# The convolution's normalisation inside the routing stage instead of a stage of its own

## The edit

`conv_norm` is removed. Its arithmetic is done in `route` for each tile of 128 tokens, as further tasks in the lists: the mean of tile i, centring of tile i - 1, the variance of tile i - 2 and so on, with the output projection of tile i - 6. `w_out` is loaded in eight pieces at the start of `route`, into buffers that the stage uses later, and split in steps 0 to 5. The turning of the experts' biases moves into `plan`. The ranks move to the bank of the logits, to make room for the mean and the variance. TensorE's and GpSimd's lists are unrolled and no longer loop.

```diff
         self.eng.wait_ge(self.sem, self.base + self.n)
 
 
+def unrolled(eng, n, tasks):
+
+
+
+    for i in range(n + max(lag for lag, task in tasks)):
+        for lag, task in tasks:
+            if lag <= i < n + lag:
+                task(i - lag, (i - lag) % 2, (i - lag) // 2)
...
-            conv_norm(k)
-            if stop == "conv_norm":
-                return k
             route(k)
...
-def conv_norm(k):
-
-
-    nc, a = k.nc, k.a
-    SPAN = 512
...
+        gain = sb("gain", [P, CC])
+        shift = sb("shift", [P, CC])
+        side = two("side", [P, CC, P])
+        sig = two("sig", [P, CC, P])
+        deviation = two("deviation", [P, P])
...
-        rk_ps = ctx.enter_context(nc.psum_tensor("route_rk_ps", [P, 512], F32))
-
+        mv_ps = ctx.enter_context(nc.psum_tensor("route_mv_ps", [P, 512], F32))
+
...
+        W_STEPS = [[0], [1], [2], [3], [4, 5], [6, 7]]
+
+        b_low = slice(2 * EXPERTS, 3 * EXPERTS)
+        b_raw = x_t[0]
+        w_raw = h2 + hn + h2b + [hnT[:, :, :].rearrange("p k t -> p (k t)"), x_t[1]]
...
+                        sp.wait_ge(bias_split, 1)
+                    if isinstance(t, int) and t == 1:
+                        sp.wait_ge(w_low_odd, KD // 2)
+                    wait(sp, ss_ready, t - 1)
                     sp.dma_start(x_t[par][:, :], x[ds(t * P, P), :]).then_inc(x_loaded[par], 16)
...
-                pipeline(sp, TILES, [(3, store_h2), (1, store_hn), (0, load)])
+                pipeline(sp, TILES, [(9, store_h2), (7, store_hn), (5, load)])
-                pipeline(pool, TILES, [(0, scatter)])
+                def weight_low(t, par, m):
+                    for kk in weights_at(t):
+                        if kk % 2 == 1:
+                            pool.wait_ge(w_high_ready, kk + 1)
+                            pool.tensor_tensor(w_low[:, kk, :], w_raw[kk][:, :],
+                                               w_high[:, kk, :].bitcast(F32), ALU.subtract).then_inc(w_low_odd, 1)
+
+                def shift_rows(t, par, m):
+                    pool.wait_ge(sigmoid_ready, t + 1)
+                    for c in range(CC):
+                        ins = pool.tensor_scalar(z(t, c), z(t, c), gain[:, c:c + 1], shift[:, c:c + 1],
+                                                 ALU.mult, ALU.add)
+                    ins.then_inc(shifted, 1)
+
+                pool.wait_ge(ln_loaded, 32)
+                unrolled(pool, TILES, [(4, shift_rows), (9, scatter), (0, weight_low)])
...
-                    if isinstance(t, int) and t == 1:
-                        act.wait_ge(small_loaded, 96)
-                        nc.scalar.activation(b_parts[:, :], b_raw[:, :], ACT.Copy).then_inc(bias_high, 1)
                     wait(act, proj_ready, t - 1)
+                    act.wait_ge(swished, t + 1)
                     for (where, column), slices in sources:
                         nc.scalar.activation(mixed_high[par][:, slices, :], where[:, :, ds(t * P + column, P)],
                                              ACT.Copy).then_inc(mixed_high_ready, 1)
@@ -1264,7 +1156,7 @@
-                    nc.scalar.activation(squares[:, :], h2[par][:, :], ACT.Square, accum_out=ss[par][:, :]) \
+                    nc.scalar.activation(x_t[par][:, :], h2[par][:, :], ACT.Square, accum_out=ss[par][:, :]) \
-                pipeline(act, TILES, [(3, copy_gates), (2, copy_turned), (0, split_high), (1, square),
-                                      (2, exponentials)])
+                def square_conv(t, par, m):
+                    act.wait_ge(centred, t + 1)
+
+                    wait(act, var_ready, t - 1)
+                    nc.scalar.activation(side[par][:, :, :], z(t), ACT.Square).then_inc(squared, 1)
+
+                def root_conv(t, par, m):
+                    act.wait_ge(var_ready, t + 1)
+
+                    if isinstance(t, int):
+                        act.wait_ge(mean_ready, min(t + 3, TILES))
+                    else:
+                        act.wait_ge(mean_ready, t + 3)
+                    wait(act, scaled, t - 1)
+                    nc.scalar.activation(deviation[par][:, :], mv_ps[:, P:2 * P], ACT.Sqrt, scale=1.0 / CONV,
+                                         bias=k.eps[:, 1:2]).then_inc(deviation_ready, 1)
+
+                def sigmoid_conv(t, par, m):
+                    act.wait_ge(scaled, t + 1)
+                    wait(act, swished, t - 1)
+                    if isinstance(t, int) and t == 0:
+                        act.wait_ge(ln_loaded, 32)
+                    for c in range(CC):
+                        ins = nc.scalar.activation(sig[par][:, c, :], z(t, c), ACT.Sigmoid, scale=gain[:, c:c + 1],
+                                                   bias=shift[:, c:c + 1])
+                    ins.then_inc(sigmoid_ready, 1)
+
+                def weight_high(t, par, m):
+                    if isinstance(t, int) and t == 2:
+                        act.wait_ge(b_loaded, 48)
+                        nc.scalar.activation(b_parts[:, :], b_raw[0:3 * EXPERTS, :], ACT.Copy).then_inc(bias_high, 1)
+                    for kk in weights_at(t):
+                        act.wait_ge(w_loaded[kk], 32 if kk < GROUP else 16)
+                        nc.scalar.activation(w_high[:, kk, :], w_raw[kk][:, :], ACT.Copy) \
+                          .then_inc(w_high_ready, 1)
+
+                pipeline(act, TILES, [(9, copy_gates), (3, root_conv), (8, copy_turned), (6, split_high), (7, square),
+                                      (8, exponentials), (1, square_conv), (4, sigmoid_conv), (0, weight_high)])
...
                     pe.wait_ge(mixed_low_ready, 2 * t + 2)
+                    if t == 0:
+                        pe.wait_ge(w_low_even, KD // 2)
+                        pe.wait_ge(w_low_odd, KD // 2)
...
                     wait(pe, gateT_ready, t)
+                    wait(pe, rank_taken, t)
...
+                    nc.tensor.matmul(lg_ps[:, 2 * P:2 * P + EXPERTS], before[:, :], chosen[par][:, :], start=True, stop=True)
+                    nc.tensor.matmul(lg_ps[:, 2 * P + EXPERTS:2 * P + 2 * EXPERTS], ones[:, :], chosen[par][:, :],
...
-                pipeline(pe, TILES, [(0, project_left), (2, ranks), (1, turn), (2, biases), (0, project_right),
-                                     (1, router)])
+                def mean(t, par, m):
+
+                    wait(pe, centred, t)
+                    for c in range(CC):
+                        mm = nc.tensor.matmul(mv_ps[:, 0:P], ones[:, :], z(t, c), start=c == 0, stop=c == CC - 1)
+                    mm.then_inc(mean_ready, 1)
+
+                def variance(t, par, m):
+                    pe.wait_ge(squared, t + 1)
+
+                    pe.wait_ge(centred, min(t + 2, TILES))
+                    wait(pe, deviation_ready, t)
+                    for c in range(CC):
+                        mm = nc.tensor.matmul(mv_ps[:, P:2 * P], ones[:, :], side[par][:, c, :], start=c == 0,
+                                              stop=c == CC - 1)
+                    mm.then_inc(var_ready, 1)
+
+                unrolled(pe, TILES, [(6, project_left), (8, ranks), (7, turn), (8, biases), (2, variance), (0, mean),
+                                     (6, project_right), (7, router)])
...
-                    if isinstance(t, int) and t == 1:
-                        dve.wait_ge(bias_high, 1)
-                        low = slice(2 * EXPERTS, 3 * EXPERTS)
-                        nc.vector.tensor_tensor(b_parts[low, :], b_raw[low, :], b_parts[low, :].bitcast(F32),
-                                                ALU.subtract).then_inc(bias_split, 1)
...
-                    put.after(nc.vector.tensor_tensor(rank_all[:, :], rk_ps[:, 0:EXPERTS], k.count[:, :], ALU.add))
-                    nc.vector.tensor_tensor(k.count[:, :], rk_ps[:, EXPERTS:2 * EXPERTS], k.count[:, :], ALU.add) \
+
+                    dve.wait_ge(gateT_ready, t + 1)
+                    put.after(nc.vector.tensor_tensor(rank_all[:, :], lg_ps[:, 2 * P:2 * P + EXPERTS], k.count[:, :], ALU.add))
+                    nc.vector.tensor_tensor(k.count[:, :], lg_ps[:, 2 * P + EXPERTS:2 * P + 2 * EXPERTS], k.count[:, :], ALU.add) \
                       .then_inc(rank_taken, 1)
-                pipeline(dve, TILES, [(3, put_rows), (3, add_biases), (0, split_low), (1, residual), (2, pick_top),
-                                      (1, norm_rows), (2, weigh_top)])
+                def centre(t, par, m):
+                    dve.wait_ge(mean_ready, t + 1)
+
+                    wait(dve, deviation_ready, t - 1)
+                    nc.vector.scalar_tensor_tensor(out=z(t), in0=spread(mv_ps[:, 0:P]), scalar=-1.0 / CONV, in1=z(t),
+                                                   op0=ALU.mult, op1=ALU.add).then_inc(centred, 1)
+
+                def scale_conv(t, par, m):
+                    dve.wait_ge(deviation_ready, t + 1)
+                    nc.vector.reciprocal(deviation[par][:, :], deviation[par][:, :]).then_inc(inverted, 1)
```

(131 more changed lines are left out.)

1 line of the change is left out of this document (removed).

## The program it belongs to

```python
def conv_group(u, dw_w, dw_b, ln_g, ln_b):
    ...
    hc = layer_norm(hc, ln_g, ln_b)
    return jax.nn.silu(hc)

def reference(...):
    ...
        attn = windowed_attention(q, k, v, attn_sink[l])
        conv = conv_group(u, dw_w[l], dw_b[l], conv_ln_g[l], conv_ln_b[l])
        h = h + jnp.concatenate([attn, conv], axis=-1) @ w_out[l]
        h = h + moe(rms_norm(h, norm2_g[l]), router_w[l], router_b[l], w_gate_up[l],
                    b_gate_up[l], w_down[l], b_down[l])
```

## Where the time went without the edit

| What | us |
|---|---|
| time, median of 3 runs (3619.5 to 3626.33) | 3624.44 |
| the profiled execution's own time | 3617.39 |
| its span in the trace | 3615.8 |
| TensorE busy, whole span | 3456.6 (96%) |
| VectorE busy | 2279.0 (63%) |
| ScalarE busy | 1544.4 (43%) |
| GpSimd busy | 828.0 (23%) |
| TensorE busy in the 61 us from 739 to 800 (in `conv_norm`), granted clock 0.81 | 30.89 |
| one VectorE pass over 128x2048 in `conv_norm` (L1072, L1078, L1083) | 2.29 |
| one VectorE reciprocal of 128x512 (L1077) | 3.35 |
| the four sigmoids of 128x512 of one span on ScalarE (L1045) | 2.93 |
| the squares of 128x2048 of one span on ScalarE (L1040) | 1.91 |

### Its profile

One profiled execution on the slowest core, in us unless ns is written; L12 is line 12 of the kernel. 1 busy time (PEld: TensorE's weight loads), 2 busy tenths in 40 slices (PEclk: granted clock), 3 DMA queues, 4 the chain that ended last, 5 costly groups with the idle time before them and its releaser, 6 DMA issues.

```text
span 3615.8 us, 61501 instructions
## 1 busy us (share of the span) xinstructions
PE 3456.6 (96%) x22082; PEld 3045.9 (84%) x22082; DVE 2279.0 (63%) x3011; ACT 1544.4 (43%) x2161; POOL 828.0 (23%) x772
## 2 busy tenths in 40 slices
PE   7999989949985999999999999999999999999998
PEld 5777766627865999999999999999999999999997
DVE  2299987755654555555555566666666676676675
ACT  2222246653432333334444444444445445454554
POOL 0000032331221222222222222321221222222322
PEclk8999999979987999999999999999999999999999
DMA  3000000022224555555556656666667777667666
GB/s 113 24 18 24 1 25 0 0 53 97 102 90 133 153 163 175 174 171 172 173 176 177 179 174 186 194 213 213 205 216 218 217 225 222 217 219 231 217 214 198
DMA packets 385224, 539.62 MB, mean 149 GB/s; under 512 B 22242, under 2 KB 288483, under 8 KB 385092
## 3 DMA queue, kind: packets, MB, share of 16 engines
q1 hardware_dynamic: 356372, 454.56, 38.2%
q0 software_dynamic: 25712, 82.50, 10.0%
q10 hardware_dynamic: 3040, 1.14, 0.1%
HBM read 478.74 MB, written 59.38 MB: 149 GB/s over the span
## 4 chain that ended last, share of the span: by engine, by line
PE 68%; DMA 0%; DVE 0%; issue 0%; ACTq 0%; ACT 0%; POOLq 0%
PE experts_gu_ps L1885 14%; PE experts_gu_ps L1886 14%; PE experts_gu_ps L1884 14%; PE experts_dn_ps L1900 8%; PE experts_dn_ps L1898 8%; PE experts_dn_ps L1899 8%; PE experts_xt_ps L1863 2%; DMA experts_xs<-hn_rows,experts_index 0%; DMA experts_index<-slot_list 0%; DVE experts_wl L1932 0%; ACTq L1687 0%; DVE experts_xl L1940 0%; ACT experts_xh L1805 0%; POOLq L1600 0%; POOLq L1730 0%
## 5 line engine op out<-in xcount | busy, mean ns | idle before, releaser
L1884 PE MATMUL experts_gu_ps<-experts_xh,experts_wh 128*128 128x256 f32 (+12 forms) x4096 | 1185.2, 289 | 2.9 <-DVE experts_xl L1940 1.6
L1885 PE MATMUL experts_gu_ps<-experts_xl,experts_wh 128*128 128x256 f32 (+12 forms) x4096 | 1185.8, 289 | 0.0
L1886 PE MATMUL experts_gu_ps<-experts_xh,experts_wl 128*128 128x256 f32 (+12 forms) x4096 | 1185.0, 289 | 0.0
L1932 DVE TENSOR_TENSOR experts_wl<-experts_raw,experts_wh 128x2048 fp32r<-128x2048 f32 x388 | 1012.0, 2615 | 196.2 <-ACT experts_wh L1799 196.2
L1884 PEld LDWEIGHTS experts_gu_ps<-experts_xh,experts_wh 128*128 128x128 f32 x4096 | 779.3, 190 | 4.9 <-issue 3.7
L1885 PEld LDWEIGHTS experts_gu_ps<-experts_xl,experts_wh 128*128 128x128 f32 x4096 | 779.7, 190 | 1.2
L1886 PEld LDWEIGHTS experts_gu_ps<-experts_xh,experts_wl 128*128 128x128 f32 x4096 | 779.2, 190 | 0.2 <-issue 0.2
L1799 ACT ACTIVATE experts_wh<-experts_raw 128x2048 fp32r<-128x2048 f32 x388 | 740.3, 1908 | 12.2 <-DMA experts_raw<-in_w_gate_up 11.3
L1966 DVE TENSOR_SCALAR experts_g_act<-experts_gu_ps,bias_gu 128x256 f32<-128x256 f32 (+1 forms) x256 | 137.8, 538 | 630.7 <-PE experts_gu_ps L1886 630.7
L1898 PE MATMUL experts_dn_ps<-experts_wh,experts_ah 128*128 128x512 f32 x1232 | 491.4, 399 | 0.0
L1828 ACT ACTIVATE experts_sg<-experts_g_act 128x256 f32<-128x256 f32 (+1 forms) x256 | 118.3, 462 | 857.1 <-DVE experts_g_act L1966 857.1
(11 more groups left out here) (235 smaller groups left out, 3677.5 us busy)
## 6 DMA issues: line engine op xcount, KB each, us to landing
experts_raw<-in_w_gate_up SPq DMA_DIRECT2D x520, 512.0 KB, 4.6
experts_raw<-in_w_down SPq DMA_DIRECT2D x256, 512.0 KB, 4.7
project_x_rows<-in_x SPq DMA_DIRECT2D x16, 512.0 KB, 3.4
route_x_t<-in_x SPq DMA_DIRECT2D x16, 512.0 KB, 4.0
hn_rows<-route_hn SPq DMA_DIRECT2D x16, 512.0 KB, 2.8
out<-route_h2b SPq DMA_DIRECT2D x16, 512.0 KB, 2.7
project_w_in<-in_w_in SPq DMA_DIRECT2D x8, 896.0 KB, 12.0
conv_norm_w_raw<-in_w_out SPq DMA_DIRECT2D x2, 1024.0 KB, 10.2
```

The lines of the kernel that those rows point to most:

```text
L1884: nc.tensor.matmul(o, h[:, kk, at], xh[:, kk, 0:width], start=kk == 0, stop=False)
L1885: nc.tensor.matmul(o, h[:, kk, at], xl[:, kk, 0:width], start=False, stop=False)
L1886: mm = nc.tensor.matmul(o, lo[:, kk, at], xh[:, kk, 0:width], start=False, stop=kk == KD - 1)
L1932: nc.vector.tensor_tensor(wl[c % 3][:, ks, :], raw[(2 * c + part) % 3][:, :, :], wh[c % 3][:, ks, :].bitcast(F32), ALU.subtract) \
```

## A guess before measuring

The prediction took TensorE to limit the routing steps, with a half-idle 80 us stage removed before them. It summed 3624 - 47 (lead-in) + 23 (sums in full steps) = 3600 us, range 3584 to 3619.

## Measured

Change in run time: -0.68%.

| | us |
|---|---|
| kernel before, median of 4 executions (3618.72 to 3626.33) | 3621.97 |
| changed kernel, median of 4 executions (3594.97 to 3600.36) | 3596.91 |
| ratio | 0.9932, 95% interval 0.9920 to 0.9943 |
| profiled execution of the changed kernel, its span | 3597.68, 3594.7 |

The change takes about 25 us, 0.7%. The timeline of ScalarE in the changed kernel shows the new lead-in, from the end of attention to the split of the first tile (start, duration, operation, idle time before it); it answers to the earlier trace rows.

The account below looks back on a forecast made before the run.

Parts of the forecast that it names:

- The lead-in, forecast at 33 us to the first tile's split, saving 47: Between attention and routing's first tile split: an 80 us stage is replaced by a ramp of about 33 us, saving 47.
- The estimate for what follows the arrival of the weights: In the ramp, after the first weight split about 19 us after attention: splitting, first tile's chain and setup add 14 us.
- The sums in full steps, forecast at +23 us: In full routing steps on TensorE: 22 of the 32 mean and variance sums, 1.05 us each, add 23 us.
- I add no wait: In routing steps: VectorE's and ScalarE's new work stands mostly behind operations that release ranks and biases, so no wait added.
- the third table load in ScalarE's list: In each routing step: ScalarE gains about 3.3 us with a third table load of 1.28, staying below TensorE's 17.3 us.
- The way to slower that the forecast named, steps of 20 us: Routing steps: in-order engines wait for each other, 20 us a step instead of 17.3, about 3654 us; slower: chance 0.07.
- The biases' turning in the planning stage: In planning: turning the biases runs beside a chain of small operations and transfers and costs nothing.
- The experts are untouched: In the expert stage after routing: the change alters nothing there, so no time was added or saved.

## Afterwards

### Why the prediction was right

The kernel went from 3621.97 to 3596.91 us. The forecast was 3600 us, in a range of 3584 to 3619: 47 us saved in front of the first projection, 23 us added to the routing steps. The two places where the time changes, and the direction in each, were right. Both terms were too large, by about 9 and 11 us, and a wait that went away was missed. That the errors cancelled to 3 us is luck.

**Main cause.** The chain of the normalisation and the splitting of `w_out` no longer fill a stage of their own in which TensorE half idles: the first projection's matmul starts 43.6 us after attention instead of 81.25. The changed kernel pays part of it back in the routing steps, where TensorE is the limit: 11.8 us. Together that is the 25.8 us by which the span from attention to the experts fell. Two runs part it. With the early, shared loading and splitting of `w_out` undone and the normalisation still inside the routing stage, 17.8 of the 25.8 us stayed; with that weight part alone put into the kernel before, 5.5 us were gained. So with the normalisation in place about two thirds is its move, with the stage boundary that went with it, and the weights' new schedule is worth 5.5 us alone and 8 us on top. The boundary by itself was not tried; from the end of GpSimd's last operation in the old stage (810.70) to the first split in routing (814.22) it is 3.5 us, an estimate of what it cost. These shares depend on what else is there, as the two kinds of work run beside each other. With the normalisation left out of both kernels they still differed by 17.5 us from attention to the experts: the kernel before then had nothing beside GpSimd's 18.47 us of low parts. The normalisation itself cost 36.2 us in its own stage and 27.9 in routing.

**The lead-in, forecast at 33 us to the first tile's split, saving 47.** It was 41.2 us, saving 38.4. The estimate for what follows the arrival of the weights, 14 us for splits and the first tile's chain, was the mis-sized term. ScalarE's last wait for a transfer, 3.1 us for the experts' biases, ended 16.0 us after attention (751.37), where the forecast had 19; what followed took 25.2 us. The forecast counted the chain of one tile, but in the last two steps of the ramp it is ScalarE's whole list that counts: root, square, table load, four sigmoids, two weight splits, table load, 8.0 us a step. By the first matmul the saving is 37.65 us, not 38.4: VectorE's low part of the first tile took 1.65 us beside GpSimd's last low part of `w_out`, and 0.69 in the kernel before. With the normalisation left out of the changed kernel the first matmul came 29.7 us after attention, 13.9 earlier.

**The sums in full steps, forecast at +23 us.** From the first matmul to the experts it was +11.8 us. The forecast priced a pair of sums (mean and variance, eight matmuls, 16 weight loads in the trace) at 2.1 us from the router's weight loads; between the expert biases and the router, where it was put in, it added 1.78 us. With three of four matmuls of each sum taken away, and all work of the other engines kept, the steps fell from 16.42 to 15.09 us and the stretch by 13.5 us, so it is TensorE that pays. At 0.89 us each the 22 sums are 19.6 us; the rest of the difference to 11.8 is mostly the wait in the next paragraph.

**What was missed: a wait went away.** The forecast wrote "I add no wait", and in the full steps none shows. It saw the third table load in ScalarE's list and took it as a cost without effect. But the new order moved a load. The convolution's square root now runs early in the step, so the square root's table is already in place when a tile's squares are done, and the ranks come 0.64 us sooner: 7.94 to 7.30 us after the router. A single dummy square root, put into the idle time of each step of the kernel before, gave 7.31 us, a step of 14.63 us instead of 15.17, and 3610.96 us against 3622.58, a ratio of 0.9971 (0.9962 to 0.9981). In the changed kernel this holds for the steps in which the convolution's root runs, about eleven of them: 7 us, an estimate. A smaller return was the clock. When the projection began, the granted clock was 0.50, that is 1.2 GHz, in both kernels (819 to 822 us before, 779 to 782 after). Before, TensorE had been idle for 32.13 us, and its first 14 matmuls came about 0.43 us apart and the later ones 0.23; after, it had been idle for 6.60 us, and the first 7 did: about 1.4 us, an estimate from these rows. The ranks took 0.13 us more a step, about 1.4 us. Together 19.6 - 7 - 1.4 + 1.4 is 12.6 us, against 11.8 measured.

**The way to slower that the forecast named, steps of 20 us** with the copy of the gates held up behind the sigmoids, did not come: the step was 16.42 us, with TensorE busy 60.00 of 60 us. The biases' turning in the planning stage cost nothing that shows: from the last tile's squares to the experts it was 51.1 us before and 51.3 after.

**"The experts are untouched" missed 3.4 us.** In the changed kernel the first expert matmul came 15.7 us after the start of the expert stage instead of 12.3. GpSimd fetched its list of tokens 0.87 us behind the first weights instead of just ahead of them, and waited 6.77 us for it instead of 3.97. In the three executions in which GpSimd was late (the changed kernel, the one with fewer columns for the sums, and the one with the weight part undone) two packets of the kind "instruction" moved in the 3.5 us before its fetch, and in the five others none; there the first matmul came after 12.0 to 12.4 us. That GpSimd waited for its own code fits this, but is not shown: no run tried it.

### What to carry to other kernels

Work of a half-idle stage can be moved beside a stage that one engine limits, and in the full steps its price was only what it asked of that engine: here 1.78 us for eight matmuls, at the place where they went in. It pays in the ramp too. The ramp of a software pipeline is longer than the latency of one item: here its last two steps each took as long as ScalarE's whole list, 8.0 us. Shorter lists in the ramp, or the small loads ordered ahead of what waits for them (3.1 us for the biases), are what I would try next; no run here tried it. And where functions of different tables alternate on ScalarE, it matters less how many loads there are than which of them stands between a result and its reader: a dummy activation in idle time moved one and gave 0.3%. Where code is moved, look also at what starts first in a stage behind it: here 3.4 us went there.

### What the runs showed of the hardware

A switch of tables cost 1.30 us from the end of one activation to the start of the next (861.11 to 862.41 in the kernel before), of which the load is 1.28. The Trainium skill, page "ScalarE: Activation LUTs", section "What ACT_TABLE_LOAD costs", states 1283 ns for the load, which the trace agrees with, and about 1380 ns more for a drain. No such drain shows in these rows: here the measurement decides, and a switch was half of the 2.66 us stated.

```profile
860.92 0.19 ACT L1267 ACTIVATION_READ_ACCUMULATOR route_squares<-route_h 128x1 f32 x1
861.12 1.28 ACT L1270 ACT_TABLE_LOAD   x1
862.41 0.29 ACT L1270 ACTIVATE route_root<-route_ss,eps 128x1 f32<-128x1 f32 x1
```

The timelines of VectorE and GpSimd in the kernel before show what ended its separate stage; ahead of each row stands the same operation at another time.

```profile
797.88 2.28 DVE L1083 TENSOR_TENSOR conv<-conv,conv_norm_side 128x2048 f32<-128x2048 f32 x1
...
804.08 4.42 DVE L1083 TENSOR_TENSOR conv<-conv,conv_norm_side 128x2048 f32<-128x2048 f32 x1 [3.26 <-POOL conv L991]
```

```profile
777.11 4.67 POOL L996 TENSOR_TENSOR w_low<-conv_norm_w_raw,w_high 128x1024 fp32r<-128x1024 f32 x2
...
804.01 6.69 POOL L996 TENSOR_TENSOR w_low<-conv_norm_w_raw,w_high 128x1024 fp32r<-128x1024 f32 x2
```

Side by side VectorE's pass and GpSimd's two low parts took 4.42 and 6.69 us; they took 2.28 us with GpSimd idle (797.88) and 4.67 us with VectorE idle or in a reciprocal (777.11). Each lengthened by 2.0 to 2.1 us, nearly the length of one operation of the other engine, as if they took turns. The Trainium skill, page "SBUF — State Buffer", section "Terms", says that VectorE and GpSimd take one pair of ports in turn, each for a whole instruction; these rows agree with that. When every other low part went to VectorE, the fourth span's scaling on VectorE took 2.30 us (793.21) instead of 4.46 (793.49), with GpSimd's low part ending 0.15 us after it began (793.36); the stage's last pass on VectorE still took 4.42 us (801.77). So fewer such meetings are a part of the 5.7 us by which that run's first matmul came earlier; how large a part was not measured.
